# Halved first loads, later squares, values ahead of the first query and key scales from a diagonal

### Which function is being tuned?

```python
h = rms_norm(x, norm_mix_g)
# q|k|v of differential attention, q|k|v of stick-breaking attention, two gates
proj = h @ w_in
y_diff = differential_attention(dq, dk, dv, rel_bias, lam, subln_g, lambda_init)
y_sb = stick_breaking_attention(sq, sk, sv)
x = x + (sigmoid(gate0) * (y_diff @ w_branch_diff)
         + sigmoid(gate1) * (y_sb @ w_branch_sb)) @ w_out
h = rms_norm(x, norm_ffn_g)
a = causal_depthwise_conv(h @ w_up_a)
x = x + (gelu(a) * (h @ w_up_b)) @ w_ffn_down
return rms_norm(x, norm_final_g)
```

### What was edited?

The norm vector g is the first transfer of the main queue. The first piece of x is loaded in two halves of 512 positions (one from ScalarE's queue), and the first two weight blocks in two halves of four channel pieces each, and they are converted in halves. TensorE takes the three products in the order rounded x rounded, weight remainder, x remainder, waits for each operand by itself, and does both key blocks for one piece before the next. Squares are taken one piece later, and their additions later still. Two value blocks come ahead of the first query, in banks 4 to 7, and the row sums are formed after the first part of the values. The sixteen instructions of products that formed the scales by key are gone: VectorE multiplies RB by an identity and reduces. There are 13 warm-up products in place of 15, and two more weight blocks are loaded ahead of the bias tables.

```diff
     k_blocks("d", 0, 2)
+    v_halves("d", 0)
     one("Q", "d", 0)
-    s.append(("V", "d", 0, 0))
-    s.append(("V", "d", 0, 1))
     one("Q", "d", 1)
...
-WARM_UP = 15
+WARM_UP = 13
+EARLY = 4
...
+        def split_done(n):
+
+            return (e_lo, n + 3) if n < 2 else (w_lo, SPLIT.index(n) - 1)
...
-                    groups.append(("V", s[1], s[2], b, (turn + b) % 4))
+                    groups.append(("V", s[1], s[2], b, (6, 7, 4, 5)[b] if s[1:3] == ("d", 0) else (turn + b) % 4))
...
         project_to(2)
         steps.append(("scales",))
-        project_to(at["V", "d"][0] + 1)
+        project_to(at["V", "d"][0] + 1, [[("row_sums",)]])
+        project_to(at["V", "d"][1] + 1)
         steps.append(("bias",))
...
-                x_load(0)
-                w_load(0)
-                x_load(1)
-                w_load(1)
-                for k in range(2, KT):
+                def early_load(n):
+                    sp.dma_start(raw(n)[:, 0:EARLY * P], t["weights"][n][:, 0:EARLY * P]).then_inc(e_ld[n], 16)
+
+                def rest_load(n):
+                    sp.dma_start(raw(n)[:, EARLY * P:], t["weights"][n][:, EARLY * P:]).then_inc(w_loaded(n)[0], 16)
+
+                sp.dma_start(g_mix[:, :], t["norm_mix_g"]).then_inc(g_ld, 16)
+                early_load(0)
+                sp.dma_start(XT[:, 0, 512:S], t["xt"][0][:, 512:S]).then_inc(x0_ld, 16)
+                early_load(1)
+                for k in range(1, 4):
+                    x_load(k)
+                rest_load(0)
+                rest_load(1)
+                for k in range(4, KT):
                     x_load(k)
                 w_load(2)
                 w_load(3)
                 sp.dma_start(packed[:, :], t["packed"]).then_inc(c_ld, 16)
+                sp.dma_start(lam_v[:, :, :], t["lambdas"]).then_inc(c_ld, 16)
+                w_load(4)
                 sp.dma_start(XO[:, :, :], t["xt"][:, :, Q0:].rearrange("k p q -> p k q")).then_inc(xo_ld, 16)
-                sp.dma_start(lam_v[:, :, :], t["lambdas"]).then_inc(c_ld, 16)
+                w_load(5)
...
-                act.dma_start(g_mix[:, :], t["norm_mix_g"]).then_inc(g_ld, 16)
+                act.dma_start(XT[:, 0, 0:512], t["xt"][0][:, 0:512]).then_inc(x_ld[0], 16)
                 act.preload_act_table_set("natural_log_exp_and_others")
...
+                def h_piece(k, at):
+                    act.activation(HT[:, 0, k, at], XT[:, k, at], ACT.Copy, scale=g_mix[:, k:k + 1]).then_inc(h_hi, 1)
+
+                def early(n):
+                    act.wait_ge(e_ld[n], 16)
+                    act.activation(pair(n)[:, 0, 0:EARLY * P], raw(n)[:, 0:EARLY * P], ACT.Copy).then_inc(e_hi, 1)
+
+                def rest(n):
+                    act.wait_ge(*w_loaded(n))
+                    act.activation(pair(n)[:, 0, EARLY * P:], raw(n)[:, EARLY * P:], ACT.Copy).then_inc(e_hi, 1)
+
+                def square(k):
+                    if k >= 4:
+
+                        act.wait_ge(s_acc, k - 3)
+                    to = SQX[:, k % 3, :] if k else acc[:, :]
+                    act.activation(to, XT[:, k, :], ACT.Square).then_inc(s_sq, 1)
...
+                h_piece(0, slice(0, 512))
+                early(0)
+                act.wait_ge(x0_ld, 16)
+                h_piece(0, slice(512, S))
+                early(1)
+                for k in range(1, KT):
                     act.wait_ge(x_ld[k], 16)
-                    act.activation(HT[:, 0, k, :], XT[:, k, :], ACT.Copy, scale=g_mix[:, k:k + 1]).then_inc(h_hi, 1)
-                    if k < 2:
-                        hi(k)
-                    if k >= 3:
-
-                        act.wait_ge(s_acc, k - 2)
-                    if k == 0:
-                        act.activation(acc[:, :], XT[:, k, :], ACT.Square).then_inc(s_sq, 1)
-                    else:
-                        act.activation(SQX[:, k % 2, :], XT[:, k, :], ACT.Square).then_inc(s_sq, 1)
+                    h_piece(k, slice(0, S))
+                    if k == 3:
+                        rest(0)
+                        rest(1)
+                    square(k - 1)
                 hi(SPLIT[2])
+                square(KT - 1)
...
+                    for c in range(2):
+                        act.wait_ge(s_bc, c + 1)
+                        act.activation(RB[:, c * 512:(c + 1) * 512], bank(4 + c), ACT.Ln, bias=eps[:, 0:1],
+                                       scale=1.0 / D).then_inc(s_rt, 1)
                     act.wait_ge(s_rt, 2)
-                    act.activation(rr[:, 1, :], rr[:, 0, :], ACT.Exp, scale=-0.5).then_inc(s_rr, 1)
+                    act.activation(RB[:, :], RB[:, :], ACT.Exp, scale=-0.5).then_inc(s_rb, 1)
+                    act.wait_ge(s_rb, 1)
+                    act.activation(RBQ[:, :], RB[:, Q0:S], ACT.Copy).then_inc(s_rb, 1)
...
+                h_piece(0, slice(0, 512), 1)
+                early(0, slice(0, EARLY * P), 1)
+                h_piece(0, slice(512, S), 2)
+                early(1, slice(0, EARLY * P), 2)
+                for k in range(1, KT):
+                    h_piece(k, slice(0, S), k + 2)
+                    if k == 3:
+                        early(0, slice(EARLY * P, D), 3)
+                        early(1, slice(EARLY * P, D), 4)
+                    if k >= 3:
+                        add(k - 2)
+                lo(SPLIT[2])
+                add(KT - 2)
+                add(KT - 1)
...
+                    dve.wait_ge(s_rb, 1)
+                    dve.wait_ge(s_mem, 7)
+                    dve.tensor_tensor(DG, RB[:, :].rearrange("p (k c) -> p k c", k=KT),
+                                      ident[:, :].rearrange("p (a c) -> p a c", a=1).to_broadcast((P, KT, P)),
+                                      ALU.mult).then_inc(s_dg, 1)
+                    dve.wait_ge(s_dg, 1)
+                    dve.tensor_reduce(rr[:, 1, :], DG, AX.X, ALU.add).then_inc(s_rr, 1)
...
+                def row_sums():
 
                     pe.wait_ge(s_acc, KT - 1)
                     for c in range(2):
-                        last = pe.matmul(bank(4 + c), ones[:, :], acc[:, c * 512:(c + 1) * 512],
-                                         start=True, stop=True)
-                    last.then_inc(s_bc, 1)
-
-                def scales_by_key():
-
-                    for k in range(KT):
-                        last = pe.matmul(PS[:, 7, k:k + 1], acc[:, k * P:(k + 1) * P], ones[:, 0:1],
-                                         start=True, stop=True)
-                    last.then_inc(s_sum, 1)
+                        pe.matmul(bank(4 + c), ones[:, :], acc[:, c * 512:(c + 1) * 512],
+                                  start=True, stop=True).then_inc(s_bc, 1)
 
                 def first_keys(n, k):
 
-                    if n == 0:
-                        pe.wait_ge(h_lo, k + 1)
-                    if k == 0:
-                        wait_weights(pe, n)
                     w = w_view(n, KT)
                     for c in range(2):
-                        for i, j in ((0, 0), (0, 1), (1, 0)):
+
+                        h_at = k + 2 if k else c + 1
+                        for i, j in ((0, 0), (1, 0), (0, 1)):
+                            if (i, j) == (0, 0):
+                                pe.wait_ge(h_hi, h_at)
+                                if k in (0, EARLY):
+                                    pe.wait_ge(e_hi, n + 1 + (2 if k else 0))
+                            elif i:
+                                if k in (0, EARLY):
+                                    pe.wait_ge(e_lo, n + 1 + (2 if k else 0))
+                            else:
+                                pe.wait_ge(h_lo, h_at)
...
-                        for j in range(KT + 2):
-                            if j >= 2:
-                                first_keys(1, j - 2)
-                            if j == KT - 1:
-                                scales_on_rows()
-                            if j == KT:
-                                scales_by_key()
-                            if j < KT:
-                                first_keys(0, j)
+                        for k in range(KT):
+                            first_keys(0, k)
+                            first_keys(1, k)
...
+                            if groups[g][4] >= 4 and part >= 2:
+
+                                pe.wait_ge(s_rt, part - 1)
...
-                        pe.wait_ge(s_rb, 1)
-                        pe.wait_ge(s_rr, 1)
+                        pe.wait_ge(*read(group_of[SLOTS.index(("V", "d", 0, 1)), 3]))
```

More of the change, by code:

```diff
@@ L198, in build @@
         AT = sbuf(three, "AT", [P, KT, Q])
+        DG = AT[:, :, 0:P]
         HS = sbuf(three, "HS", [P, KT, 2 * HALO])
@@ L213, in build @@
         XT = sbuf(two, "XT", [P, KT, S])
-        SQX = sbuf(two, "SQX", [P, 2, S])
+        SQX = sbuf(two, "SQX", [P, 3, S])
         acc = sbuf(two, "acc", [P, S])
@@ L248, in build @@
         x_ld = [sem(f"x_loaded{k}") for k in range(KT)]
+        x0_ld = sem("x_second_half_loaded")
```

(94 more changed lines are left out.)

### What did one profiled run look like?

One profiled execution on the slowest core, in us unless ns is written; L12 is line 12 of the kernel. 1 busy time (PEld: TensorE's weight loads), 2 busy tenths in 40 slices (PEclk: granted clock), 3 DMA queues, 4 the chain that ended last, 5 costly groups with the idle time before them and its releaser, 6 DMA issues.

```text
span 456.4 us, 8002 instructions; the slowest of 8 cores (452.7 to 456.4 us)
## 1 busy us (share of the span) xinstructions
PE 441.9 (97%) x3170; PEld 409.5 (90%) x3170; DVE 232.4 (51%) x553; ACT 182.8 (40%) x375; POOL 12.5 (3%) x26
## 2 busy tenths in 40 slices
PE   5999999989999999999999999999999999999993
PEld 5779997879977899988999999999999999999992
DVE  1975412667114551257764766743317565555554
ACT  3945231413222332346453553513246434434444
POOL 1041000000000010000000000000000000000001
PEclk9799999999999999999999999999999999999999
DMA  7972102303201100201320099987999899999401
GB/s 212 322 252 72 69 9 85 93 0 139 93 0 47 46 2 1 92 18 76 95 93 0 1 297 314 338 298 229 240 330 325 282 306 319 317 321 314 156 1 46
DMA packets 21044, 71.34 MB, mean 156 GB/s; under 512 B 2376, under 2 KB 3820, under 8 KB 21008
## 3 DMA queue, kind: packets, MB, share of 16 engines
q1 hardware_dynamic: 20864, 70.84, 47.8%
q10 hardware_dynamic: 144, 0.00, 0.0%
HBM read 70.31 MB, written 0.52 MB: 155 GB/s over the span
## 4 chain that ended last, share of the span: by engine, by line
PE 93%; DVE 3%; DMA 2%; ACT 1%; issue 1%; SPq 0%; ACTq 0%; DVEq 0%
PE PS L1233 20%; PE PS L1217 12%; PE PS L1258 9%; PE PS L1437 9%; PE PS L1450 9%; PE PS L1471 7%; PE PS L1184 5%; PE PS L1416 3%; PE PS L1386 3%; PE PS L1301 3%; PE PS L1374 3%; DMA RA<-in_weights 2%; PE PS L1357 2%; PE PS L1332 2%; PE PS L1401 2%; PE PS L1248 2%
## 5 line engine op out<-in xcount | busy, mean ns | idle before, releaser
L1233 PE MATMUL PS<-WA,HT 128*128 128x256 f32 x768 | 96.9, 286 | 0.0
L1233 PEld LDWEIGHTS PS<-WA,HT 128*128 128x128 f32 x768 | 93.7, 192 | 1.2 <-issue 0.7
L1217 PE MATMUL PS<-HT,WA 128*128 128x512 f32 x288 | 69.5, 394 | 0.0
L1217 PEld LDWEIGHTS PS<-HT,WA 128*128 128x128 f32 x288 | 53.1, 188 | 11.5 <-issue 0.7
L810 DVE TENSOR_TENSOR WA<-RA,WA 128x1024 fp32r<-128x1024 f32 x22 | 26.8, 1219 | 28.8 <-ACT WA L612 28.6
L1471 PE MATMUL PS<-WA,GH 128*128 128x512 f32 x132 | 35.6, 407 | 0.0
L1437 PEld LDWEIGHTS PS<-H,RBW 128*128 128x128 f32 x256 | 31.0, 190 | 1.3
L1437 PE MATMUL PS<-H,RBW 128*128 128x130 f32 x256 | 31.2, 274 | 0.0
L1450 PE MATMUL PS<-H,RBW 128*128 128x128 f32 x256 | 31.2, 275 | 0.0
L1258 PE MATMUL PS<-HQ,RA 128*128 128x130 f32 x256 | 30.9, 275 | 0.0
L1258 PEld LDWEIGHTS PS<-HQ,RA 128*128 128x128 f32 x256 | 30.3, 190 | 0.5
(11 more groups left out here) (156 smaller groups left out, 651.0 us busy)
## 6 DMA issues: line engine op xcount, KB each, us to landing
RBW<-in_weights SPq DMA_DIRECT2D x72, 512.0 KB, 6.4
RA<-in_weights SPq DMA_DIRECT2D x50, 512.0 KB, 5.6
XT<-in_xt SPq DMA_DIRECT2D x8, 512.0 KB, 11.4
XO<-in_xt SPq DMA_DIRECT2D x1, 520.0 KB, 17.6
BT<-in_rel_win SPq DMA_DIRECT2D x1, 512.0 KB
GF<-in_norm_final_g SPq DMA_DIRECT2D x1, 512.0 KB, 9.1
out_y<-ZR SPq DMA_DIRECT2D x2, 256.0 KB, 2.2
packed<-in_packed SPq DMA_DIRECT2D x1, 190.0 KB, 15.2
```

The source lines that it names most:

```text
L1217: last = pe.matmul(bank(groups[g][4]), w[:, i, k, :], HT[:, j, k, c * 512:(c + 1) * 512], start=k == 0 and i == j, stop=k == KT - 1 and i ...
L1233: last = pe.matmul(PS[:, groups[g][4], x * 256:(x + 1) * 256], HT[:, j, 4 * kh + k, kt * P:(kt + 1) * P], w[:, i, k, :], start=kh == 0 and ...
```

### What were the times without the change?

| | |
|---|---|
| median of 3 runs | 458.18 us (457.78 to 458.39) |
| the profiled execution's own time | 458.1 us |
| span of its slowest core (core 1) | 456.4 us |
| spans of the eight cores | 452.7 to 456.4 us |
| PE busy | 441.9 us, 97% |
| PE weight loads (PEld) busy | 409.5 us, 90% |
| VectorE (DVE) busy | 232.4 us, 51% |
| ScalarE (ACT) busy | 182.8 us, 40% |
| PE's share of the chain that ended last | 93% |

### What was expected?

The prediction took TensorE to set the time. It summed 3.7 (earlier first product) + 1.7 (scale products gone) + 0.5 (clock) - about 0.4 (stalls) = 5.5 us saved, giving 452.7 us, range 450.3 to 455.5.

### What happened to the run time?

Run time went down by 0.67%.

Ten executions of each kernel: 458.60 us before and 455.47 us after, a ratio of 0.9933 with a 95% interval of 0.9922 to 0.9945. The kernel got faster by 3.1 us, not by 5.5 us. The chip of the first three experiments granted TensorE a lower clock in most executions, the kernel before among them, so of those three runs only times and spans at the usual clock (above 0.98) are used, and their questions were put again on other chips.

A forecast was written before the change was run, and what follows sets the result against it.

The forecast's parts named there:

- What the head saves should survive: TensorE's chain from 12.36 us to the end has hardly a wait, so time saved at the start should stay saved.
- The first product 3.7 us earlier: At the start: first product at 8.6 us, from halves landing sooner and 1.7 us less conversion, less a two-queue loss.
- half the bytes land 2 to 3 us sooner: Transfers ahead of the first product: 0.5 MB instead of 1 MB has to land, estimated 2 to 3 us sooner.
- TensorE stays the limit, 0.4 us of stalls, 0.5 us of clock: First key blocks: TensorE limits except about 1 us around k = 1; about 0.4 us lost to stalls, 0.5 us gained from clock.
- The sixteen products, 1.68 us, leave TensorE; their replacement lies beside the values: Scales by key: 1.68 us of products leave TensorE; the VectorE replacement lies beside 23 us of value products.

The follow-up runs named there:

- the first three experiments: First runs: changed kernel with one weight conversion moved, 452.42 to 454.28 us; changed kernel with old head, 474.65 us; kernel before with only key scales changed, 475.79 us.

### Why was the prediction half right?

**Outcome.** The forecast was 452.7 us, 5.5 us faster. Measured were 455.47 us against 458.60 us, 3.1 us faster (ratio 0.9933, 0.9922 to 0.9945). The direction and the place of the gain were right; the size was not, and the measured time lies at the slow end of the range that was given (450.3 to 455.5 us).

**The main cause.** The new head, which starts TensorE earlier, is the whole gain, and a new wait behind the query projections gives back most of what else was saved. With the old head put back under the rest of the change (whole loads and conversions, the old order of the first products), the kernel took 458.83 us against 458.58 us before, ratio 1.0016 (0.9993 to 1.0039). With the new wait taken away, by one weight conversion moved behind two short copies, it took 453.55 us where the changed kernel took 455.22 us and the kernel before 457.96 us on the same chip.

**"What the head saves should survive": this step failed.** The forecast took TensorE's unbroken chain before the change as proof that microseconds saved at its head stay saved. But the change also moves the first query from before the values to behind them, next to the second. The weights of the fourth key block are loaded into the raw place of the weights with slot number four lower. That was a value block before, which was converted, and so free, long ahead (the transfer was issued at 43.02 us and converted at 63.05 us); now it is the first query's block, free only when that query has been multiplied. ScalarE's order has the conversion of those key weights ahead of the query's copy, so on the slowest core ScalarE waited 5.19 us for a transfer issued at 60.77 us with the copy behind it, and the first scores waited 0.57 to 1.57 us (0.99 us in the mean of the cores). Moving only that conversion behind the two queries removed the wait on every core and took 1.7 us off the time. The traces show half of that, first scores 0.85 us earlier in the mean; the rest was not traced.

**"The first product 3.7 us earlier": mis-sized in this execution.** The first product came 10.66 - 7.50 = 3.16 us earlier in the mean of the cores, but the slowest core sets the time, and from the slowest core before to the slowest after it was 12.36 - 10.02 = 2.34 us. On that core the half block of weights landed just ahead of 9.24 us, hardly sooner than the whole one before (9.87 us): the estimate that half the bytes land 2 to 3 us sooner did not hold there. With whole transfers and all else as changed, the first product came 1.6 us later in the mean (one execution of each), so the halving does carry about half of the earlier start. Executions differ by as much as the miss: in three profiles with the old head the first product starts at 10.66 to 11.06 us in the mean of the cores, in four with the new one at 7.03 to 7.50 us, 3.2 to 4.0 us earlier.

**"TensorE stays the limit, 0.4 us of stalls, 0.5 us of clock": the clock held, the stalls were mis-sized.** From the first key product to the last, with row sums and scales taken out, the cores took 38.28 - 10.66 - 3.40 = 24.22 us before (38.28 us is where the first query started, 3.40 us are the row sums and the scales by key) and 32.30 - 7.50 = 24.80 us after: 0.6 us more, where 0.1 us less was forecast. By the granted clock of the stretches behind the first product (their length times what the clock lacked of 1.00), the lower clock cost 2.0 us in the mean before and 1.3 us after, 0.7 us of gain. (On the core that the forecast read it cost 2.5 us before, not 1.8 us: the reading ended at 16 us, and the clock was still 0.66 from 16 to 18 us.) So the stalls took about 1.3 us. The forecast had named about 1 us of them and counted 0.4 us. TensorE stood idle between key products for 0.94 us in the mean, against 0.11 us before, and for 2.84 us on the core that started first (5.72 us), mostly waiting for the next pieces of x. In a second profile of the changed kernel no core's clock fell in the keys, and the same stretch took 31.35 - 7.24 = 24.11 us, so the sign is that of one execution.

**"The sixteen products, 1.68 us, leave TensorE; their replacement lies beside the values": right in the new order, and only there.** The scales' work on VectorE caused no wait of its own after the change. With the diagonal put alone into the old order, it delayed the last half of keys, the values waited 1.88 us for that half's bank and the first query 0.77 us, and the kernel took 460.83 us, ratio 1.0040 (1.0026 to 1.0053). In the new order, with the old head too, no such wait stood in the values on any core: the values ahead of the query, in four banks of their own, are what makes the replacement harmless (order and banks were not separated). The price of that order was the wait at the first scores.

**The sum.** From the start of the third key block to the first scores it took 5.54 us before and 6.73 us after in the mean of the cores, so the wait cost 1.19 us, 0.20 us more than the idle time that the profile shows. Up to the first scores, in the mean: 3.16 us from the start, less 0.58 us in the keys, plus 1.68 us of products, less 1.19 us of wait, is 3.07 us; measured 70.34 - 67.28 = 3.06 us. Of the 2.4 us between that and the forecast's 5.5 us, the wait that was not seen is the largest part (1.2 us), the keys are 0.7 us and the start 0.5 us. From the slowest core before to the slowest after, which set the time, it is 2.34 + 0.41 + 1.68 - 1.77 = 2.66 us, measured 72.25 - 69.60 = 2.65 us: there the wait took 1.8 us and the start fell 1.4 us short, while the keys came out 0.3 us better than forecast.

### What carries over to other kernels?

When blocks change their order, follow the buffers as well as the engines: a ring of four places ties each load to the block four slots earlier, and a swap can turn a place that was free early into one that is free last. On an in-order engine, a conversion that waits for a transfer belongs behind every short copy that somebody else is waiting for. A gain at the head of a kernel on eight cores is worth what it brings the slowest of them, not the mean.

### What was not expected of the hardware?

Transfers at the start land very differently from core to core. In the changed kernel ScalarE could start on the first half of x at 4.03 us on core 3 and at 6.96 us on core 7, with the same program; the first product started between 5.72 and 10.02 us. From 0 to 6 us the cores moved 81 to 184 GB/s, between 16 and 18 us 273 to 389 GB/s.

The granted clock did not fall on all cores. On core 7, where TensorE was idle for 3.16 us ahead of the first product, it was 0.51 from 10 to 12 us, the lower level. On core 0 no single wait between key products was over 1.3 us, yet the clock was 0.71 from 12 to 14 us and 0.50 from 14 to 16 us. Core 6 was busy for nearly the same times (0.79 us from 10 to 12 us and 1.42 us from 12 to 14 us, against 0.77 and 1.41 us on core 0) and stayed at 1.00; what tells the two apart the records don't show. Before the change, cores 0 and 3 stood idle ahead of their first products for the same time, 3.29 and 3.28 us: core 3 ran at 0.50 from 10 to 16 us, core 0 at 1.00 throughout. In a second profile of the changed kernel all eight cores stayed at 1.00 from 6 to 30 us. The Trainium skill (TensorE: Matmul & The Clock Gate, section HAM oscillation) tells of a kernel that waited for transfers between short bursts of products and began each burst at the lower clock. Core 7 agrees, with 0.51 behind its wait; of cores 0 and 6, with waits of 1.2 us at most, one fell and the other did not.
